# Moving the token-major projection of layer 2 out of the opening stage and into the RWKV stage

## Chip, cores and metric

The kernel runs on one core of a Trainium2 chip. The metric is the device time of one execution in microseconds, smaller is better: 3769.05 us, the median of three runs (3767.85 to 3771.04).

## What is computed

Two blocks follow one another, all in float32, for 1024 tokens of 1024 channels. The change lies in the first block, a stack of two layers of this form:

```
for layer in range(2):
    h = rms_norm(x, norm_g[layer])
    cols = split_columns(h @ w_in[layer])     # 3448 columns: gate 1024, gdn q/k/v 1152,
                                              # gdn a/b 24, mla cq/ckv/kr 352, rwkv r/k/v/wd/ad 896
    y_gdn  = gdn_branch(...)                  # gated delta rule, both directions
    y_mla  = mla_branch(...)                  # attention through low-rank q and kv
    y_rwkv = rwkv7_branch(...)                # RWKV-7 recurrence, both directions, 4 heads of 64
    x = x + (concat(y_gdn, y_mla, y_rwkv) * silu(cols['gate'])) @ w_out[layer]
```

The columns `gdn a/b` and `mla` together are 376 wide (24 + 352). They are the only ones that later stages want token-major: tokens on the partitions, in the buffer tm_hbm of 1024 x 376. The change is about when these 376 columns are computed.

## The kernel before

Each layer runs as a row of stages; between two stages all engines meet at a barrier. Within a stage each engine (TensorE "PE", VectorE "DVE", ScalarE "ACT", GpSimd "POOL", and SyncE "SP", which only issues DMAs) has a program of its own, in the order written by hand; steps wait on counters of other engines' steps (`VEC`, `ACT`, `PE`, `POOL`) and on DMA counters. An instruction that waits holds up everything behind it on its engine or queue. Layer 1 is `L == 0`, layer 2 is `L == 1`; in the trace the buffers of layer 2 have `_again` in their names.

**Opening stage** (lines 246 to 736). The normalised, transposed input hT (8 slices of 128 channels x 1024 tokens) is projected onto the 896 RWKV columns in seven blocks (`project`, L413), shifted and mixed on DVE (`mix`), and the values are turned token-major (`turn_values`, L453; copies L552 and L735). The first TM_NOW = 120 of the 376 columns are projected here token by token tile (`narrow`, L399, eight tiles of 8 matmuls, copy L519, store L314). In layer 1 that is woven into the normalisation at the start; in layer 2 the eight tiles stand at the end of PE's program, two of them between the value transposes. hT is stored to hT_hbm meanwhile, and SP ends the stage by waiting for its stores.

**RWKV stage** (lines 738 to 1435). hT's space is reused, and tokens are processed in 8 chunks of 128.
- The *front* (L1025 to L1029) prepares chunks 0 to 3, one cycle of the loop each. On PE: `pairs(s, 0..3)` (L864, each four products of 64 x 128 by 64 x 256), then `keys(s)` (L874, transposes). On DVE: `decays` (scans L1223, L1226), `masks` for each pair (L1244, L1245), `keys` (L1233 to L1235). On ACT: `decays` (L1098 to L1104), `take_out(s, 0)` after the mask of pair 1, `take_out(s, 1)` after the mask of pair 3 (L1112 to L1116), then the copy `keys` (L1121). The results of `pairs` and `keys` take turns in two pairs of PSUM banks, so `pairs(s+1, 1)` waits for ACT's copy of `keys(s)`.
- Then DVE inverts 32 x 32 blocks of the four chunks in 60 short steps (`inverses`, L1283 to L1295), using the scratch rank1. PE in the meantime runs `late_columns(0..6)` (L904): the other TM_LATE = 256 token-major columns, one tile of 128 tokens at a time, with weights late_w and a tile of hT reloaded from hT_hbm into one of two buffers late_h. ACT copies each out (L1127), SP stores it (L1403) and reloads the buffer (L1389).
- `join` (L1005) puts the inverses together: 128 small products (L1011), the first half of the last tile (`last_tile`, L894, four of eight matmuls), 128 small products (L1020), the second half. Then the recurrence over chunks starts (`keys_on_state`, L921), and chunks 4 to 7 are prepared beside it, with a second inversion whose idle PE time is filled with gate columns (`fill`).
- SP issues in this order at the start: masks, decays and keys of chunk 0 (L1371, L1375), late_w (L1393), the hT tiles 0 and 1 (L1389), then the decays and keys of chunks 1 to 5, each after its buffer is free, then the late tiles' reloads and stores.

On PE each float32 matmul shows as two instructions, so a tile of eight matmuls is x16.

Of the kernel before, what the change touches and what calls it, by code (L numbers as in the profile page):

```python
# [29 lines left out]
P = 128  # L30
DEPTH, DM, SEQ = 2, 1024, 1024
# [105 lines left out]
def build(nc, io, values):  # L137
    with ExitStack() as ctx:
# [97 lines left out]
        for L in range(DEPTH):  # L236
# [5 lines left out]
            with ExitStack() as st:  # L242
# [4 lines left out]
                with ExitStack() as st2, nc.Block() as block:  # L247
                    wt = sbuf(st2, "w_tm", [P, KD, TM_NOW])
# [6 lines left out]
                    tm_out = sbuf(st2, "tm_out", [P, 2, TM_NOW])  # L255
# [28 lines left out]
                    def narrow_bank(t):  # L284
                        return 2 + t % 2 if L == 0 else t % 2
# [8 lines left out]
                    def _(sp):  # L294
# [36 lines left out]
                        else:  # L331
                            layer_params()
                            low_rank_weights()
                            narrow_weights()
# [33 lines left out]
                        if L:  # L368
                            token_tiles_out()
                        for n in range(2):  # L370
                            sp.wait_ge(*DMA[f"tm_out{n}"])
                            if n < ND:
                                sp.wait_ge(*DMA[f"dec_out{n}"])
                            sp.wait_ge(*DMA[f"bb_out{n}"])
# [4 lines left out]
                    def _(pe):  # L379
# [11 lines left out]
                        def narrow(t):  # L391
                            if L == 0:
                                pe.wait_ge(*VEC[f"h{t}_1"])
                            if t >= 2:
                                pe.wait_ge(*ACT[f"tm{t - 2}"])
                            elif L:
                                pe.wait_ge(*ACT[f"proj6_{t}"])
# [85 lines left out]
                        if L:  # L483
                            pe.wait_ge(*DMA["w_tm"])
                            narrow(0)
# [3 lines left out]
                        if L:  # L489
                            narrow(1)  # L490
# [4 lines left out]
                        if L:  # L495
                            for t in range(2, NT):
                                narrow(t)

                    @block.scalar
                    def _(act):  # L500
# [85 lines left out]
                        if L:  # L586
                            narrow(0)
                        values(1, 5, 0, 3)
                        if L:
                            narrow(1)  # L590
                        values(1, 6, 3, 7)
                        if L:
                            for t in range(2, NT):
                                narrow(t)
# [143 lines left out]
                with ExitStack() as st2:  # L738
# [11 lines left out]
                    fo = sbuf(st2, "fo_w", [P, 2, REST])  # L750
# [13 lines left out]
                    rank1 = sbuf(st2, "rank1_w", [P, 256])  # L764
# [5 lines left out]
                    late_w = hflat[:, 6144:8192].rearrange("p (k n) -> p k n", k=KD)  # L770
                    late_h = [hflat[:, 8192:9216].rearrange("p (k n) -> p k n", k=KD),
# [54 lines left out]
                    TURNS += [f"late{n}" for n in range(NT - 1)] + ["pc0_0", "pc0_1", "of0_0", "of0_1"]  # L826
# [10 lines left out]
                    begin("rw_chunk")  # L837
                    with nc.Block() as block:
                        @block.tensor
                        def _(pe):  # L840
# [45 lines left out]
                            def last_tile(b, k0, k1):  # L886
                                name, h, w = (("late", late_h[1], late_w), ("fill", fh[:, 1], fw))[b]
                                if k0 == 0:
                                    pe.wait_ge(*DMA.upto("late_h1" if b == 0 else "fh1", NT // 2))
# [3 lines left out]
                                for k in range(k0, k1):  # L893
                                    q = pe.matmul(ps[:, WB, 0:REST], lhsT=h[:, k, :], rhs=w[:, k, :], start=(k == 0), stop=(k == KD - 1))  # L894
# [3 lines left out]
                            def late_columns(n):  # L898
                                b = claim(f"late{n}")
                                if n == 0:  # L900
                                    pe.wait_ge(*DMA["late_w"])
                                pe.wait_ge(*DMA.upto(f"late_h{n % 2}", n // 2 + 1))
                                for k in range(KD):
                                    q = pe.matmul(ps[:, b, 0:TM_LATE], lhsT=late_h[n % 2][:, k, :], rhs=late_w[:, k, :], start=(k == 0), stop=(k == KD - 1))  # L904
                                q.then_inc(*PE(f"late{n}"))
# [119 lines left out]
                            for s in range(4):  # L1025
                                for em in range(4):
                                    pairs(s, em)
# [3123 lines left out]
```

## Time and profile before

| | |
|---|---|
| time of the runs, median (lowest to highest) | 3769.05 us (3767.85 to 3771.04) |
| time of the profiled execution | 3769.02 us |
| its span, first to last instruction | 3767.2 us |
| PE busy | 3479.3 us (92%) |
| DVE busy | 2253.2 us (60%) |
| ACT busy | 1242.9 us (33%) |
| POOL busy | 282.0 us (7%) |
| granted PE clock, mean | 0.970 |

Times of rows are microseconds from the span's start. "Busy" PE is not PE at its peak, since matmuls are pipelined. The granted clock is the share of full speed (2.4 GHz) that TensorE was given. Brackets at the end of a timeline row tell how long the engine had been idle and what released it.

### The profile page before, as it was taken

What the parts mean: (1) busy time and instruction counts of PE and PEld (TensorE: products, weight loads), DVE (VectorE), ACT (ScalarE), POOL (GpSimd) and SP (SyncE); (2) the same over time, 40 slices, a digit from 0 to 9 for tenths busy, and PEclk for the clock granted to TensorE, in tenths of its full rate; (3) what the DMA queues carried; (4) which work ended last, traced back from release to release, by engine and by line L of the source; (5) the groups of instructions that cost most, each with busy time, mean ns of one, the idle gap of its engine ahead of it and who ended that gap; (6) DMA issues with size and microseconds to landing.
All of it is one profiled execution on the core that took longest, in us unless ns stands there. A gap on an engine that the chain in (4) does not pass through costs nothing. (4 is left out here: it accounts for less than half of the span.)

```text
span 3767.2 us, 65830 instructions
## 1 busy us (share of the span) xinstructions
PE 3479.3 (92%) x27928; PEld 2122.7 (56%) x27928; DVE 2253.2 (60%) x3987; ACT 1242.9 (33%) x2181; POOL 282.0 (7%) x233
## 2 busy tenths in 40 slices
PE   7788988989999888888989998999999997999999
PEld 4367436676644467545766644666666664444444
DVE  3575467876652476457976754476666667433453
ACT  3353354534431254254634532121221221321002
POOL 0010100000000010000000000222222221000000
PEclk9899999999999999999999998999999998999999
DMA  4334112220053323312220042111111102213221
GB/s 168 106 88 137 53 34 84 78 102 11 10 188 111 100 88 100 95 43 79 80 105 9 10 151 82 35 46 40 46 46 40 45 18 84 84 50 112 89 95 45
DMA packets 302163, 281.51 MB, mean 75 GB/s; under 512 B 18208, under 2 KB 274592, under 8 KB 301872
## 3 DMA queue, kind: packets, MB, share of 16 engines
q1 hardware_dynamic: 301872, 277.30, 22.9%
q8 instruction: 222, 3.64, 0.4%
q14 instruction: 69, 0.57, 0.0%
HBM read 203.93 MB, written 73.33 MB: 74 GB/s over the span
## 5 line engine op out<-in xcount | busy, mean ns | idle before, releaser
L3456 DVE SCALAR_TENSOR_TENSOR cv<-glu,params,cv 128x1024 f32<-128x1024 f32 x240 | 361.0, 1504 | 6.4
L1492 PE MATMUL ps<-hT,w_cols 128*128 128x512 f32 x576 | 253.5, 600 | 8.1 <-PEq L160 8.1
L413 PE MATMUL ps<-hT,w_cols 128*128 128x512 f32 x448 | 196.0, 595 | 1.6 <-PEq L160 1.6
L1492 PEld LDWEIGHTS ps<-hT,w_cols 128*128 128x128 f32 x576 | 110.5, 192 | 146.3 <-issue 144.3
L3752 PE MATMUL ps<-hT,wr 128*128 128x512 f32 x360 | 161.7, 593 | 0.0
L413 PEld LDWEIGHTS ps<-hT,w_cols 128*128 128x128 f32 x448 | 84.3, 190 | 109.1 <-issue 109.1
L3432 POOL TENSOR_TENSOR Sp<-Sp,Rp 128x520 f32<-128x520 f32 (+1 forms) x56 | 88.5, 1580 | 565.5 <-DVE W L3473 565.5
L3215 PE MATMUL ps<-hT,w_f 128*128 128x347 f32 x384 | 116.2, 462 | 5.3 <-DMA w_f<-in_w_in 5.3
L3230 PE MATMUL ps<-w_i,hT 128*128 128x128 f32 x1024 | 120.7, 278 | 0.0
L3230 PEld LDWEIGHTS ps<-w_i,hT 128*128 128x128 f32 x1024 | 116.1, 192 | 2.2 <-issue 1.6
L3752 PEld LDWEIGHTS ps<-hT,wr 128*128 128x128 f32 x360 | 68.5, 190 | 86.0 <-issue 86.0
L3215 PE MATMUL ps<-hT,w_glu_a 128*128 128x347 f32 x384 | 114.2, 456 | 0.4 <-ACT sgb L3396 0.4
L3222 PE MATMUL ps<-hT,w_g 128*128 128x512 f32 x256 | 114.1, 599 | 0.0
L3215 PE MATMUL ps<-hT,w_glu_b 128*128 128x347 f32 x384 | 113.4, 454 | 0.0
L3069 PE MATMUL ps<-w_out,mT 128*128 128x512 f32 x256 | 113.4, 602 | 0.0
L3069 PE MATMUL ps<-w_out_again,mT_again 128*128 128x512 f32 x256 | 113.1, 601 | 0.0
L3222 PE MATMUL ps<-hT,w_q 128*128 128x512 f32 x256 | 111.2, 593 | 0.0
L3752 PE MATMUL ps<-combos_even,sums_of_w 128*128 128x512 f32 x240 | 107.9, 592 | 0.0
L3215 PEld LDWEIGHTS ps<-hT,w_f 128*128 128x128 f32 x384 | 73.0, 192 | 44.8 <-DMA w_f<-in_w_in 5.7
L2576 PE MATMUL ps<-kT_again,qT_again 96*128 96x512 f32 x192 | 95.8, 624 | 1.9 <-PEq L160 1.9
L3838 ACT COPY kept_sums<-ps 128x512 f32<-128x512 f32 x46 | 26.9, 585 | 210.6 <-PE ps L3752 210.4
L3435 POOL TENSOR_TENSOR Rp<-Rp 128x520 f32<-128x520 f32 (+1 forms) x56 | 94.2, 1683 | 4.4
(930 smaller groups left out, 7147.7 us busy)
## 6 DMA issues: line engine op xcount, KB each, us to landing
w_cols<-in_w_in SPq DMA_DIRECT2D x32, 512.0 KB, 3.9
wr<-in_w_in SPq DMA_DIRECT2D x24, 512.0 KB, 5.2
hT_hbm<-hT SPq DMA_DIRECT2D x2, 4096.0 KB, 13.9
hT<-hT_hbm SPq DMA_DIRECT2D x2, 4096.0 KB, 15.4
fh<-hT_hbm SPq DMA_DIRECT2D x16, 512.0 KB, 4.7
fh_again<-hT_hbm SPq DMA_DIRECT2D x16, 512.0 KB, 4.6
x<-in_x SPq DMA_DIRECT2D x8, 512.0 KB, 8.4
ahead<-kb_hbm SPq DMA_DIRECT2D x16, 256.0 KB, 3.4
```

What stands on the lines that cost most here:

```text
L413: q = pe.matmul(ps[:, proj_bank(n, b), :], lhsT=wc[:, n % 3, k, :], rhs=hT[:, k, P + b * 512:P + (b + 1) * 512], start=(k == 0), stop=(k = ...
L1492: q = pe.matmul(ps[:, proj_bank(n, b), :], lhsT=wc[:, n % 3, k, :], rhs=hT[:, k, P + b * 512:P + (b + 1) * 512], start=(k == 0), stop=(k = ...
L2576: q = pe.matmul(ps[:, SCORES + 2 * (j % 2) + b, :], lhsT=qT[:, h, t * P:(t + 1) * P], rhs=kT[:, h, b * 512:(b + 1) * 512], start=True, sto ...
L3069: q = pe.matmul(ps[:, sum_bank(t, b), :], lhsT=mT[:, t % 2, k, :], rhs=wo[:, k, 512 * b:512 * (b + 1)], start=(k == 0), stop=(k == KD - 1))
L3215: q = pe.matmul(ps[:, BANK_X + b, 0:LONG], lhsT=wt[n][:, k, :], rhs=hT[:, k, T0 + b * LONG:T0 + (b + 1) * LONG], start=(k == 0), stop=(k = ...
L3222: q = pe.matmul(ps[:, bank + b, :], lhsT=wt[n][:, k, :], rhs=hT[:, k, P + b * 512:P + (b + 1) * 512], start=(k == 0), stop=(k == KD - 1))
L3230: q = pe.matmul(ps[:, BANK_X + b, (t % 3) * P:(t % 3 + 1) * P], lhsT=hT[:, k, t * P:(t + 1) * P], rhs=wt["i"][:, k, :], start=(k == 0), st ...
L3432: pool.tensor_tensor(S4[:, :, 0, :], S4[:, :, 0, :], R4[:, :, 1, (1 << k) - 1:1 << k].broadcast_to([P, n, 1 << k]), ALU.mult).then_inc(*PO ...
L3435: pool.tensor_tensor(R4[:, :, 1, :], R4[:, :, 1, :], R4[:, :, 0, (1 << k) - 1:1 << k].broadcast_to([P, n, 1 << k]), ALU.mult).then_inc(*PO ...
L3456: vec.scalar_tensor_tensor(out=cv[:, h % 2, :], in0=src, scalar=w, in1=cv[:, h % 2, :], op0=ALU.mult, op1=ALU.add).then_inc(*VEC(f"tap{h}_ ...
L3752: q = pe.matmul(ps[:, to, :], lhsT=a[:, k, :], rhs=b[:, k, :], start=(start and k == 0), stop=(k == 3), skip_group_check=True)
L3838: act.copy(sn[:, n // 2, :], ps[:, bank(j, "a"), :]).then_inc(*ACT(f"s{n}_{j}"))
```

## The change

- Layer 2, opening: no `narrow` tiles, no weights, copies or stores for them.
- Layer 2, RWKV stage: late_w, the tiles and their stores are 376 columns wide instead of 256.
- The first EARLY tiles (two in layer 2, one in layer 1) are computed in the front, not in the inversion: the first half of tile n (four matmuls) after `keys(n+1)`, the second half between `pairs(n+2, 1)` and `pairs(n+2, 2)`; ACT copies tile n between the two `take_out` of chunk n+2; SP reloads and stores for tile n after the loads of chunk n+3 and ahead of those of chunk n+4. These tiles go to PSUM banks WB and SB, outside the two turning pairs.
- late_h[0] and rank1 move into the buffer w_cols, since late_w now reaches to where late_h[0] was.

The diff, cut to its core:

```diff
@@ -245,14 +245,16 @@
-wt = sbuf(st2, "w_tm", [P, KD, TM_NOW])
+if L == 0:
+    wt = sbuf(st2, "w_tm", [P, KD, TM_NOW])
...
-tm_out = sbuf(st2, "tm_out", [P, 2, TM_NOW])
+if L == 0:
+    tm_out = sbuf(st2, "tm_out", [P, 2, TM_NOW])
@@ -331,7 +333,6 @@
-narrow_weights()
@@ -365,10 +366,9 @@
-if L:
-    token_tiles_out()
...
-    sp.wait_ge(*DMA[f"tm_out{n}"])
+    if L == 0:
+        sp.wait_ge(*DMA[f"tm_out{n}"])
@@ -480,21 +477,13 @@
 turn_values(0, 7, 4, 8)
-if L:
-    pe.wait_ge(*DMA["w_tm"])
-    narrow(0)
 pe.wait_ge(*VEC[f"mixed{V1}_0"])
...
 turn_values(1, 5, 0, 3)
-if L:
-    narrow(1)
 pe.wait_ge(*VEC[f"mixed{V1}_1"])
...
 turn_values(1, 4, 7, 8)
-if L:
-    for t in range(2, NT):
-        narrow(t)
@@ -583,15 +572,8 @@
-if L:
-    narrow(0)
...
-if L:
-    narrow(1)
...
-if L:
-    for t in range(2, NT):
-        narrow(t)
@@ -747,7 +729,10 @@
-fo = sbuf(st2, "fo_w", [P, 2, REST])
+NOW = 0 if L else TM_NOW
+LATE = TM_W - NOW
+EARLY = 2 if L else 1
+fo = sbuf(st2, "fo_w", [P, 2, max(REST, LATE)])
@@ -761,14 +746,14 @@
-rank1 = sbuf(st2, "rank1_w", [P, 256])
+rank1 = wflat[:, 1536:1792]
...
-late_w = hflat[:, 6144:8192].rearrange("p (k n) -> p k n", k=KD)
-late_h = [hflat[:, 8192:9216].rearrange("p (k n) -> p k n", k=KD),
+late_w = hflat[:, 6144:6144 + KD * LATE].rearrange("p (k n) -> p k n", k=KD)
+late_h = [wflat[:, 512:1536].rearrange("p (k n) -> p k n", k=KD),
@@ -823,7 +808,7 @@
-TURNS += [f"late{n}" for n in range(NT - 1)] + ["pc0_0", "pc0_1", "of0_0", "of0_1"]
+TURNS += [f"late{n}" for n in range(EARLY, NT - 1)] + ["pc0_0", "pc0_1", "of0_0", "of0_1"]
@@ -834,7 +819,10 @@
-                    begin("rw_chunk")
+                    def late_bank(n):
+                        return WB + n if n < EARLY else WB if n == NT - 1 else pair_of_banks(f"late{n}")
+
+                    begin(f"rw_chunk{L}")
@@ -886,23 +874,27 @@
+        if b == 0:
+            pe.wait_ge(*ACT["late0"])
...
-        q = pe.matmul(ps[:, WB, 0:REST], lhsT=h[:, k, :], rhs=w[:, k, :], start=(k == 0), stop=(k == KD - 1))
+        q = pe.matmul(ps[:, WB, 0:(LATE, REST)[b]], lhsT=h[:, k, :], rhs=w[:, k, :], start=(k == 0), stop=(k == KD - 1))
...
-def late_columns(n):
-    b = claim(f"late{n}")
-    if n == 0:
-        pe.wait_ge(*DMA["late_w"])
-    pe.wait_ge(*DMA.upto(f"late_h{n % 2}", n // 2 + 1))
-    for k in range(KD):
-        q = pe.matmul(ps[:, b, 0:TM_LATE], lhsT=late_h[n % 2][:, k, :], rhs=late_w[:, k, :], start=(k == 0), stop=(k == KD - 1))
-    q.then_inc(*PE(f"late{n}"))
+def late_columns(n, k0=0, k1=KD):
+    b = late_bank(n) if n < EARLY else claim(f"late{n}")
+    if k0 == 0:
+        if n == 0:
+            pe.wait_ge(*DMA["late_w"])
+        pe.wait_ge(*DMA.upto(f"late_h{n % 2}", n // 2 + 1))
+    for k in range(k0, k1):
+        q = pe.matmul(ps[:, b, 0:LATE], lhsT=late_h[n % 2][:, k, :], rhs=late_w[:, k, :], start=(k == 0), stop=(k == KD - 1))
+    if k1 == KD:
+        q.then_inc(*PE(f"late{n}"))
@@ -1023,11 +1015,17 @@
 for s in range(4):
-    for em in range(4):
-        pairs(s, em)
+    pairs(s, 0)
+    pairs(s, 1)
+    if 2 <= s < EARLY + 2:
+        late_columns(s - 2, KD // 2, KD)
+    pairs(s, 2)
+    pairs(s, 3)
     keys(s)
+    if 1 <= s < EARLY + 1:
+        late_columns(s - 1, 0, KD // 2)
 values_in(0)
-for n in range(NT - 1):
+for n in range(EARLY, NT - 1):
     late_columns(n)
@@ -1124,12 +1122,12 @@
-act.copy(fo[:, n % 2, :], ps[:, pair_of_banks(f"late{n}") if n < NT - 1 else WB, 0:TM_LATE]).then_inc(*ACT(f"late{n}"))
+act.copy(fo[:, n % 2, 0:LATE], ps[:, late_bank(n), 0:LATE]).then_inc(*ACT(f"late{n}"))
...
-act.copy(fo[:, n % 2, :], ps[:, pair_of_banks(f"fill{n}") if n < NT - 1 else WB, 0:REST]).then_inc(*ACT(f"fill{n}"))
+act.copy(fo[:, n % 2, 0:REST], ps[:, pair_of_banks(f"fill{n}") if n < NT - 1 else WB, 0:REST]).then_inc(*ACT(f"fill{n}"))
@@ -1177,9 +1175,11 @@
     take_out(s, 0)
+    if 2 <= s < EARLY + 2:
+        late_columns(s - 2)
     take_out(s, 1)
     keys(s)
-for n in range(NT - 1):
+for n in range(EARLY, NT - 1):
     late_columns(n)
@@ -1390,17 +1390,23 @@
                             loads(0)
-                            sp.dma_start(late_w[:, :, :], w_rows(w_in[:, COL_AB + TM_NOW:COL_RW])).then_inc(*DMA("late_w"))
+                            sp.dma_start(late_w[:, :, :], w_rows(w_in[:, COL_AB + NOW:COL_RW])).then_inc(*DMA("late_w"))
                             late_tile(0)
                             late_tile(1)
-                            for s in range(1, 6):
-                                loads(s)
-                            for n in range(NT):
+
+                            def late_out(n):
                                 if n + 2 < NT:
...
                                 sp.wait_ge(*ACT[f"late{n}"])
-                                sp.dma_start(tm_hbm[n * P:(n + 1) * P, TM_NOW:TM_W], fo[:, n % 2, :]).then_inc(*DMA(f"fo{n % 2}"))
+                                sp.dma_start(tm_hbm[n * P:(n + 1) * P, NOW:TM_W], fo[:, n % 2, 0:LATE]).then_inc(*DMA(f"fo{n % 2}"))
+
+                            for s in range(1, 6):
+                                loads(s)
+                                if 3 <= s < EARLY + 3:
+                                    late_out(s - 3)
+                            for n in range(EARLY, NT):
+                                late_out(n)
                             for s in range(NT):
```

## Rows read from the trace of the kernel before

**Rows 1.** Windows: layer-2 front; length, busy of PE, PEld, DVE, ACT, POOL (x), PEclk, DMA, GB/s

```profile
1305.00:1361.00 56.00, 33.11 (x201) 25.20 (x202) 38.57 (x79) 31.78 (x85) 15.83 (x22) 0.73 0.44 125
```

**Rows 2.** Timeline, end of the layer-2 opening: start, duration, engine, line, x, [idle]

```profile
1285.49 1.04 PE L453 MATMUL ps<-consts,rw_again 128*128 128x128 f32 x8
...
1290.79 10.88 PE L399 MATMUL ps<-w_tm_again,hT 128*128 128x120 f32 x96
...
1304.62 0.33 SPq L1391 DMA_DIRECT2D rwm_again<-in_consts  x1
```

**Rows 3.** Timeline, end of the layer-1 opening

```profile
154.59 1.36 PE L453 MATMUL ps<-consts,rw 128*128 128x128 f32 x11
...
159.45 0.33 SPq L1391 DMA_DIRECT2D rwm<-in_consts  x1
```

**Rows 4.** Timeline, loads at the start of the layer-2 RWKV stage

```profile
1307.05 0.65 SPq L1393 DMA_DIRECT2D hT<-in_w_in  x1
...
1312.14 3.22 SPq L1371 DMA_DIRECT2D ahead_again<-dec_hbm  x2
...
1319.06 1.37 DVE L1223 TENSOR_TENSOR_SCAN ahead_again<-consts,ahead_again 128x128 f32<-128x128 f32 x4 [3.75 <-DMA ahead_again<-dec_hbm]
```

**Rows 5.** Windows: the same stretch

```profile
1307.00:1318.75 11.75, 3.77 (x16) 2.55 (x16) 4.47 (x8) 1.44 (x5) 3.42 (x4) 0.54 1.10 320
```

**Rows 6.** Timeline, layer-2 front, cycle of chunk 2

```profile
1340.42 0.87 SPq L1371 DMA_DIRECT2D ahead_again<-dec_hbm  x2
...
1341.74 4.68 PE L864 MATMUL ps<-KR_w_again,rw_again 64*128 64x256 f32 x24 [2.14 <-ACT KBt_w_again L1121]
...
1343.85 0.43 DVE L1244 TENSOR_TENSOR rw_again<-ps,rwm_again 128x256 f32<-128x256 f32 x1 [1.53 <-PE ps L864]
...
1347.95 1.72 ACT L1112 ACTIVATE w_cols<-rw_again 32x128 f32<-32x128 f32 x4
...
1350.73 1.01 ACT L1121 COPY KBt_w_again<-ps 128x1024 f32<-128x1024 f32 x1
```

**Rows 7.** Windows: before and in that cycle

```profile
1339.75:1341.50 1.75, 0.00 (x0) 0.00 (x0) 1.72 (x6) 1.70 (x4) 0.00 (x0) 1.00 0.68 202
1342.00:1345.00 3.00, 3.00 (x16) 2.45 (x15) 1.47 (x3) 1.07 (x5) 2.60 (x4) 0.50 0.34 91
```

**Rows 8.** Timeline, layer-1 front, cycle of chunk 3

```profile
206.87 2.00 PE L864 MATMUL ps<-KR_w,rw 64*128 64x256 f32 x16 [2.14 <-ACT KBt_w L1121]
...
208.04 0.43 DVE L1244 TENSOR_TENSOR rw<-ps,rwm 128x256 f32<-128x256 f32 x1 [0.59 <-PE ps L864]
...
214.85 1.01 ACT L1121 COPY KBt_w<-ps 128x1024 f32<-128x1024 f32 x1
```

**Rows 9.** Line L1371, decay loads of all chunks: time to landing

```profile
DMA to landing us min/median/max: 2.2/2.9/6.5
```

**Rows 10.** Timeline, late tiles in the layer-2 inversion

```profile
1359.06 3.72 PE L904 MATMUL ps<-hT 128*128 128x256 f32 x16
...
1362.81 0.37 ACT L1127 COPY fo_w_again<-ps 128x256 f32<-128x256 f32 x1 [0.88 <-PE ps L904]
...
1367.35 3.69 PE L904 MATMUL ps<-hT 128*128 128x256 f32 x16 [1.12 <-DMA hT<-hT_hbm]
```

**Rows 11.** Timeline, layer-2 join

```profile
1384.27 1.97 DVE L1294 STREAM_TRANSPOSE w_cols<-Zl_w_again 128x1024 f32<-128x1024 f32 x1
...
1387.80 1.53 PE L1011 MATMUL ps<-w_cols 32*32 32x32 f32 x95
...
1390.36 2.00 PE L894 MATMUL ps<-hT,yo_w_again 128*128 128x256 f32 x8
...
1396.14 0.69 PE L921 MATMUL ps<-Zc_w_again,KR_w_again 64*64 64x64 f32 x32
```

**Rows 12.** Timeline, layer-1 inversion and join

```profile
238.17 1.97 DVE L1294 STREAM_TRANSPOSE w_cols<-Zl_w 128x1024 f32<-128x1024 f32 x1
...
241.54 2.00 PE L1011 MATMUL ps<-w_cols 32*32 32x32 f32 x128
```

More of the change, by code:

```diff
@@ L284, in narrow_bank @@
                     def narrow_bank(t):
-                        return 2 + t % 2 if L == 0 else t % 2
+                        return 2 + t % 2
                     def half(b):
@@ L391, in narrow @@
                         def narrow(t):
-                            if L == 0:
-                                pe.wait_ge(*VEC[f"h{t}_1"])
+                            pe.wait_ge(*VEC[f"h{t}_1"])
                             if t >= 2:
                                 pe.wait_ge(*ACT[f"tm{t - 2}"])
-                            elif L:
-                                pe.wait_ge(*ACT[f"proj6_{t}"])
                             for k in range(KD):
@@ L1420, in _ @@
                                         sp.wait_ge(*ACT[f"fill{n}"])
-                                        sp.dma_start(gate_hbm[n * P:(n + 1) * P, 2 * FILL:DM], fo[:, n % 2, :]).then_inc(*DMA(f"fo{n % 2}"))
+                                        sp.dma_start(gate_hbm[n * P:(n + 1) * P, 2 * FILL:DM], fo[:, n % 2, 0:REST]).then_inc(*DMA(f"fo{n % 2}"))
                                 if s == 4:
```

## The prediction, made before the changed kernel ran

> **What bounds the kernel now.** I read the page's busy shares first, then the layer-2 stages that the change touches with the timeline, then windows over single stretches for the granted clock and DMA.
>
> The end of layer 2's opening is bound by PE alone. After the last projection the value transposes and the `narrow` tiles run back to back; six of the eight tiles, 96 instructions, take 10.88 us, and the next stage's first instruction comes at 1304.62 [rows 2]. DVE and ACT have nothing but small copies there.
>
> The front of the RWKV stage is different: PE is busy 33.11 of 56 us, at a mean granted clock of 0.73 [rows 1]. First it is held by DMA: DVE waits 3.75 us for chunk 1's decays, queued behind late_w and two tiles of hT [rows 4], while the engines move 320 GB/s [rows 5]. Then it is held by a ring: ACT's copy of `keys` releases `pairs(s, 1)`; its mask releases `take_out(s, 0)`; the mask of pair 3 releases `take_out(s, 1)`; then comes the next copy. In chunk 2 the ring starts at 1341.74, take_out 1 at 1347.95 and the copy at 1350.73, 8.99 us after the start [rows 6]. The clock was 1.00 while PE idled before it and 0.50 once it worked [rows 7], so the first mask began 2.11 us after its products. In layer 1's chunk 3 it began after 1.17 us, and the copy came at 7.98 us [rows 8]: a half-speed ring costs 1.0 us.
>
> In the inversion PE is the later one: the transpose that completes the inverse starts at 1384.27 and lasts 1.97, to 1386.24, but the join starts at 1387.80, behind the seventh late tile [rows 11].
>
> **The change part by part.**
>
> *Tail of the opening, layer 2.* Without `narrow` this tail is that of layer 1: from the first transpose to the next stage's first DMA 159.45 - 154.59 = 4.86 us [rows 3], against 1304.62 - 1285.49 = 19.13 us [rows 2]. **-14.3 us.** What is late next is the last value mix on DVE and its transposes, as in layer 1. The removed copies, weight load and stores lay beside PE's work, but for the last copy and store, which are inside the 19.13.
>
> *A wider late_w.* 120 more columns are 0.49 MB, ahead of chunk 1's decays on SP. At 320 GB/s [rows 5] that is 1.5 us, straight onto DVE's wait. Bounds: 0 (as many rows as before, only longer, if the row is what costs) to 2.5 us (late_w to DVE's start moves 2.4 MB in 12.0 us, so 200 GB/s [rows 4]). I take **+1.5**, since the engines are saturated. The Trainium skill speaks against the change here: "Trainium Kernel Development and Optimization", Key Constraints, says that all issuing queues share the same 16 DMA engines. "DMA: Bandwidth & Descriptors", Specifications, has a fabric ceiling of 435 GB/s; by it the same bytes would be an estimated 1.1 us.
>
> *Price of a tile.* Sixteen 256-column instructions take 3.72 us [rows 10], eight 2.00 [rows 11]: 0.215 each and a tail of 0.3. 120 columns cost 0.113 [rows 2]. In proportion 376 columns cost 0.31: a tile 5.0 us instead of 3.4, a half 2.5 instead of 1.7.
>
> *Halves after `keys`.* They fall where PE had nothing (the idle 1339.75 to 1341.50 [rows 7] and some before). 2.5 us fit, with `pairs(s+1, 0)` behind them, before the copy of `keys` releases pair 1. Cost 0, and PE no longer idles before the ring, so I expect the ring at full clock.
>
> *Halves between pairs 1 and 2.* These are on the ring: pairs 2 and 3, hence take_out 1, wait behind them. From the full-speed ring (7.98), plus 2.5, less 0.4 by which DVE came late to pair 2 anyway (its mask of pair 1 lasts beyond that), the copy is at 10.1 against 8.99: **+2.2** for layer 2's two cycles. Bounds per cycle: +0.5 (more slack) to +3.5 (the half at half clock, 5.0 us). In layer 1, with 1.7: 9.3 against 7.98 to 8.99; I take **+0.5**. ACT's copy of a tile (0.37 us at 256 columns [rows 10]) fits into its wait for pair 3's mask, where PE makes it wait anyway.
>
> *SP.* `late_out(0)` now stands ahead of chunk 4's loads. Before, those decays were issued at 1340.42, 1.3 us before the ring [rows 6]. Now SP waits for ACT's tile copy, about 5.8 us into the ring, then issues a store; with 2.2 to 2.9 us to landing [rows 9] the decays arrive at 8.7 to 9.4. DVE wants them at about 8.6 in layer 2 (hidden, as the next ring starts at 11) and 7.8 in layer 1: **+0.3** there, 0 to 1.5 in each. Layer 2's second `late_out` delays only chunk 5, which nobody awaits.
>
> *Inversion, layer 2.* Five tiles of 5.0 instead of seven of 3.4 plus waits for hT (1.12 us before the third tile [rows 10], and so at the fifth and seventh). Tiles 2 and 3 are reloaded early, and a reload fits beside a 5.0 us tile. PE needs 25 us from about where it started (1359.06), DVE ends 27.2 us after that: the join starts 0.1 after the inverse instead of 1.56. **-1.5.**
>
> *Join, layer 2.* Both halves of the last tile are on the path to L921 (8.34 us from the join's start [rows 11]); each grows by 0.8: **+1.6** (0.8 if the first half has cover).
>
> *Layer 1.* Six tiles in the inversion: PE ends some 4 us before the inverse is complete (240.14), and the join starts at 240.2 instead of 241.54 [rows 12]: **-1.3**. But PE then idles longer than before the slow ring of rows 7. I expect the clock at half in this join; its small products are bound by issue, the 1.7 us halves by the array: **+1.3** (0 to 3.4). In layer 2 PE idles 2 us there; half that risk: **+0.6** (0 to 5). The Trainium skill, "TensorE: Matmul & The Clock Gate", Loop structure matters more than you think, warns of the same thing: PE left waiting between bursts goes cold. By it neither -1.5 nor -1.3 is free.
>
> Moving rank1 and late_h[0] costs nothing: same memory, and w_cols has no other user in those columns of the stage.
>
> Sum: -14.3 + 1.5 + 2.2 + 0.5 + 0.3 - 1.5 + 1.6 - 1.3 + 1.3 + 0.6 = **-9.1 us**. The profiled execution took 3769.02 us (span 3767.2, so 1.8 around it), equal to the median of 3769.05: 3759.9.
>
> **The rivals.**
>
> *A smaller gain through waits* (chance 0.19): late_w at its upper bound (+1.0 more), chunk 4's decays landing 3 us later than I think in both layers (+1.3 each beyond what is hidden). For: a landing took up to 6.5 us [rows 9]. Against: only one reload and one store are in flight then. Time 3763.5.
>
> *The inserted halves meet half clock* (0.10): +2.5 in each of layer 2's cycles, +1.7 in layer 1's and +1.3 in the joins. For: rows 7 show 0.50 just there. Against: PE is now busy beforehand. Time 3767.9.
>
> *The clock is better than I think* (0.14): no drop before either join (-1.9), and one more ring of chunks 0 and 1 at full speed (-1.0). Time 3757.
>
> *Slower: the inversion becomes PE-bound at half clock* (0.02). If the clock stayed at 0.50 there, five tiles would take 50 us against 27.2, and layer 1's six 41 against 27: +37, to some 3797. It decides once a tile costs over 27.2 / 5 = 5.4 us, and eats the whole gain at (27.2 + 9.1) / 5 = 7.3 us. Against: a PE that works without a break.
>
> *It doesn't shorten the opening* (0.02): SP's remaining waits for stores end the stage as late as before. Then +5.2, 3774. Against: rows 3, with the same stores.
>
> **How the numbers follow.** The forecast's chance is 0.53, with its own range 3757.5 to 3762. A measurement of this kernel can tell 0.2%, 7.5 us: the border is 3761.5. Of the forecast 0.45 lies below it; with the better clock, and a sixth of the smaller gain, faster has 0.62; same 0.34; slower 0.04. The range 3755.8 to 3765 takes in the smaller gain and most of the better clock and leaves out half clock and both slow cases, 0.18 in all with the tails.
>
> **What would show it.** Right: about 4.9 us from L453 to the next stage in layer 2; DVE's wait for chunk 1's decays near 5.2 us; the rings of chunks 2 and 3 in layer 2 at clock 1.00 and copies 10 us after their starts; joins 0.1 us behind the inverse, with clock 0.50 in layer 1; L921 9.9 us after L1011 in layer 2. Wrong: 0.50 in the rings with halves, a DVE wait for L1371 over 1 us in chunk 4, or a join behind its last tile.

## The result and the profile after

**Time.** The changed kernel takes 3755.61 us, the median of five executions (3750.25 to 3758.0), beside 3769.33 for the kernel before (3767.85 to 3771.04, five). The ratio is 0.9962, with a 95% interval of 0.9948 to 0.9977: faster, by 13.7 us or 0.4%. The forecast was 3759.9 with a range from 3755.8, so the median lies just outside, on the good side. The repeats below show what the extra 4 us were.

The profiled execution took 3755.61 us, with a span of 3753.8. The page's busy shares hardly change (the head of the page; PE had 92% of a longer span before):

```profile
span 3753.8 us, 65550 instructions
PE 3472.7 (93%) x27800; PEld 2099.2 (56%) x27800; DVE 2253.4 (60%) x3987; ACT 1241.3 (33%) x2173; POOL 282.0 (8%) x233
```

What the change does is seen only stage by stage. The end of layer 2's opening, in the timeline (start, duration, engine, line, operation, count, and in brackets idle time and what ended it), answers to [rows 2]:

```profile
1286.16 1.36 PE L450 MATMUL ps<-consts,rw_again 128*128 128x128 f32 x11
1289.10 0.77 PE L450 MATMUL ps<-consts,rw_again 128*128 128x128 f32 x5 [1.58 <-DVE rw_again L615]
1291.13 0.33 SPq L1391 DMA_DIRECT2D rwm_again<-in_consts  x1
```

The transposes (L453 before, L450 now) no longer have tiles behind them: 1291.13 - 1286.16 = 4.97 us where 19.13 stood, so -14.16.

The loads at the start of layer 2's RWKV stage, in the timeline, answer to [rows 4]:

```profile
1293.56 0.78 SPq L1393 DMA_DIRECT2D hT<-in_w_in  x1
1299.49 3.47 SPq L1371 DMA_DIRECT2D ahead_again<-dec_hbm  x2
1307.11 1.38 DVE L1223 TENSOR_TENSOR_SCAN ahead_again<-consts,ahead_again 128x128 f32<-128x128 f32 x4 [5.77 <-DMA ahead_again<-dec_hbm]
```

DVE's wait for chunk 1's decays has grown from 3.75 to 5.77 us, and its scan comes 15.98 us after the stage's first instruction instead of 14.44: +1.54. (The other 0.48 us of the longer wait are DVE's own: it was done with chunk 0's scan that much earlier.)

The ring of chunk 2, in the timeline, answers to [rows 6]:

```profile
1328.83 1.14 PE L852 MATMUL ps<-KR_w_again,rw_again 64*128 64x256 f32 x8 [0.72 <-ACT KBt_w_again L1119]
1329.89 2.79 PE L895 MATMUL ps<-hT,w_cols 128*128 128x376 f32 x8
1332.62 2.00 PE L852 MATMUL ps<-KR_w_again,rw_again 64*128 64x256 f32 x16
1333.80 0.42 DVE L1244 TENSOR_TENSOR rw_again<-ps,rwm_again 128x256 f32<-128x256 f32 x1 [2.51 <-PE ps L852]
1334.85 1.01 SPq L1371 DMA_DIRECT2D ahead_again<-dec_hbm  x2
1338.30 1.37 DVE L1223 TENSOR_TENSOR_SCAN ahead_again<-consts,ahead_again 128x128 f32<-128x128 f32 x4 [0.67 <-DMA ahead_again<-dec_hbm]
1339.11 1.01 ACT L1119 COPY KBt_w_again<-ps 128x1024 f32<-128x1024 f32 x1
1340.26 1.14 PE L852 MATMUL ps<-KR_w_again,rw_again 64*128 64x256 f32 x8 [0.43 <-ACT KBt_w_again L1119]
```

The late half (L895) stands between pair 1 and pairs 2 and 3, and DVE waits 2.51 us for the latter. Then the decays come 0.67 us late, since SP issues them only after the tile's store. From ring to ring it is 11.43 us where it was 10.15. Windows over this ring, the next, PE's last idle time before the join, and the join (columns as in [rows 1]):

```profile
1328.83:1340.26 11.43, 10.47 (x56) 6.61 (x57) 7.65 (x16) 8.08 (x21) 2.61 (x4) 1.00 0.44 127
1340.26:1350.57 10.31, 9.78 (x78) 6.75 (x79) 6.36 (x13) 7.22 (x21) 3.17 (x5) 1.00 0.40 113
1372.50:1375.80 3.30, 1.72 (x6) 0.74 (x4) 3.09 (x9) 0.47 (x1) 0.00 (x0) 1.00 0.32 111
1375.88:1385.20 9.32, 9.32 (x273) 6.56 (x274) 4.60 (x10) 4.36 (x9) 0.00 (x0) 1.00 0.04 13
```

PE is now busy 10.47 of 11.43 us, at a granted clock of 1.00 in all four, where [rows 7] had 0.50. The inversion and join of layer 2, in the timeline, answer to [rows 10, 11]:

```profile
1363.95 5.22 PE L895 MATMUL ps<-hT,yo_w_again 128*128 128x376 f32 x16
1369.00 5.22 PE L895 MATMUL ps<-hT,w_cols 128*128 128x376 f32 x16
1373.90 1.92 DVE L1294 STREAM_TRANSPOSE w_cols<-Zl_w_again 128x1024 f32<-128x1024 f32 x1
1375.88 2.00 PE L1003 MATMUL ps<-w_cols 32*32 32x32 f32 x128 [1.66 <-DVE w_cols L1294]
1377.81 2.79 PE L884 MATMUL ps<-hT,yo_w_again 128*128 128x376 f32 x8
1382.47 2.79 PE L884 MATMUL ps<-hT,yo_w_again 128*128 128x376 f32 x8
1385.19 0.69 PE L913 MATMUL ps<-Zc_w_again,KR_w_again 64*64 64x64 f32 x32
```

Tiles follow each other every 5.05 us with no wait for hT. The join starts 0.06 us after DVE's transpose ends, and takes 9.31 us instead of 8.34. Layer 1's join, in the timeline, answers to [rows 12], with windows before it, over its low clock, and after:

```profile
240.23 1.90 DVE L1294 STREAM_TRANSPOSE w_cols<-Zl_w 128x1024 f32<-128x1024 f32 x1
242.19 2.00 PE L1003 MATMUL ps<-w_cols 32*32 32x32 f32 x128 [3.58 <-DVE w_cols L1294]
244.12 3.07 PE L884 MATMUL ps<-hT,yo_w 128*128 128x256 f32 x8
249.05 1.99 PE L884 MATMUL ps<-hT,yo_w 128*128 128x256 f32 x8
250.98 0.69 PE L913 MATMUL ps<-Zc_w,KR_w 64*64 64x64 f32 x32
```

```profile
238.00:242.93 4.93, 1.35 (x57) 0.93 (x59) 4.62 (x11) 0.37 (x1) 0.00 (x0) 1.00 0.21 68
242.93:246.34 3.41, 3.41 (x95) 2.97 (x85) 2.15 (x6) 2.89 (x5) 0.00 (x0) 0.50 0.02 5
246.34:251.00 4.66, 4.66 (x144) 3.68 (x142) 1.71 (x4) 1.45 (x4) 0.00 (x0) 1.00 0.01 4
```

PE was busy 1.35 of 4.93 us ahead of the fall to 0.50; the first half of the last tile then takes 3.07 us and the second, at 1.00, 1.99.

Layer 1's rings of chunks 2 and 3 answer to [rows 8]: the start of chunk 2's in the kernel before, then the timeline after the change, and a window over its low clock:

```profile
196.88 4.69 PE L864 MATMUL ps<-KR_w,rw 64*128 64x256 f32 x24 [2.14 <-ACT KBt_w L1121]
```

```profile
197.00 1.13 PE L852 MATMUL ps<-KR_w,rw 64*128 64x256 f32 x8 [1.46 <-ACT KBt_w L1119]
198.07 1.99 PE L895 MATMUL ps<-hT,w_cols 128*128 128x256 f32 x8
207.64 1.13 PE L852 MATMUL ps<-KR_w,rw 64*128 64x256 f32 x8 [2.15 <-ACT KBt_w L1119]
```

```profile
208.80:212.21 3.41, 2.88 (x14) 2.55 (x16) 2.34 (x5) 2.41 (x9) 3.10 (x5) 0.50 0.19 52
```

The late half (L895) lies in chunk 2's ring, which takes 10.64 us from ring to ring where it took 9.99. The fall to 0.50 is in chunk 3's ring, which holds no half.

**Where the difference lies.** Between the two profiled executions the span fell by 13.4 us. The opening's tail gives -14.16; layer 2's RWKV stage, from its first instruction to L913 (L921 before), takes 94.06 instead of 91.52, +2.54; layer 1's takes 91.27 instead of 89.79, +1.48. That is -10.1. The other 3.3 us lie in stages that the change doesn't touch: +0.3 by layer 1's RWKV stage, -1.1 between the two RWKV stages, -2.5 behind the second.

### The profile page after: what moved, and what is told of

Read it like the earlier page. It is cut to its first block and busy times, and to the rows that moved or that the text cites. A ratio compares the mean times of both kernels' runs of the same rounds, so it can differ in the third digit from the quotient of the medians.

```text
span 3753.8 us, 65550 instructions
## 1 busy us (share of the span) xinstructions
PE 3472.7 (93%) x27800; PEld 2099.2 (56%) x27800; DVE 2253.4 (60%) x3987; ACT 1241.3 (33%) x2173; POOL 282.0 (8%) x233
## 5 line engine op out<-in xcount | busy, mean ns | idle before, releaser
L2582 PE MATMUL ps<-kT_again,qT_again 96*128 96x512 f32 x192 | 95.4, 621 | 2.2 <-PEq L160 2.2
```

Source lines behind the costliest of these rows:

```text
L2582: q = pe.matmul(ps[:, SCORES + 2 * (j % 2) + b, :], lhsT=qT[:, h, t * P:(t + 1) * P], rhs=kT[:, h, b * 512:(b + 1) * 512], start=True, sto ...
```

## The experiments

Four jobs ran. In each the kernels shared a chip and the executions of the kernel before. "Difference" is the mean of the executions less that of the kernel before, with its standard error; the ratio stands with its 95% interval.

| kernel | median us (executions) | difference | ratio |
|---|---|---|---|
| e1 after | 3757.71 (11) | -7.5 ± 1.7 | 0.998 [0.997, 0.999] |
| e2 layer 2 only | 3759.44 (12) | -7.3 ± 1.8 | 0.998 [0.9969, 0.9991] |
| e3 layer 1 only | 3768.23 (11) | +1.5 ± 2.1 | 1.0007 [0.9995, 1.0018] |
| e4 tail only | 3754.74 (5) | -14.4 ± 2.3 | 0.9962 [0.9948, 0.9976] |
| e5 no front tiles in layer 2 | 3767.08 (11) | -2.5 ± 1.9 | 0.9993 [0.9983, 1.0004] |
| e6 weights later | 3758.89 (10) | -10.3 ± 1.7 | 0.9973 [0.9959, 0.9987] |
| e7 weights and outputs later | 3760.98 (9) | -10.3 ± 1.8 | 0.9973 [0.9962, 0.9984] |
| e8 clock kept up | 3755.65 (7) | -12.5 ± 2.2 | 0.9966 [0.9954, 0.9978] |
| e9 after | 3759.18 (12) | -8.3 ± 1.9 | 0.9979 [0.9969, 0.999] |
| e10 one front tile in layer 2 | 3760.16 (11) | -6.4 ± 1.1 | 0.9981 [0.9973, 0.999] |
| e11 outputs later | 3753.33 (5) | -14.2 ± 0.9 | 0.9963 [0.995, 0.9976] |
| e12 after | 3757.09 (12) | -9.3 ± 1.6 | 0.9972 [0.9962, 0.9982] |
| e13 outputs later | 3757.32 (12) | -9.4 ± 1.8 | 0.9974 [0.9962, 0.9986] |
| e14 layer 2 only, outputs later | 3760.29 (12) | -6.9 ± 1.7 | 0.998 [0.9969, 0.9991] |

Medians of the kernel before: 3766.97 (29 executions, e1 to e4), 3769.12 (27, e5 to e8), 3766.48 (23, e9 to e11), 3766.82 (28, e12 to e14).

**The changed kernel again, three times** (e1, e9, e12; no edit).

> The changed kernel itself, beside the next three on the same chip. Theory A (the ledger of the prediction, corrected by the trace of after: layer 1's RWKV stage about +1 to +3, layer 2 about -11 to -12) gives -9 to -11 us. Theory B (some 3 to 5 us more come from stages that the change doesn't touch, because they now start at other moments against the changes of the granted clock) gives -12 to -15 us, with rows of untouched stages shifted by more than those of the changed ones.

> The changed kernel once more, beside the kernel before on the same chip. Theory A (the sum of the prediction holds on average, -9, with single executions of both kernels several microseconds either side of their means, by where TensorE's clock is low): the mean of its executions lies 7 to 11 us below that of the kernel before. Theory B (the true effect is the -13.7 of the first five executions, and the second set's -8 was the outlier): 12 to 15 below.

> The changed kernel a last time, as the yardstick of the two that run beside it. Theory A (mean effect -9 to -10, spread by the clock): 8 to 11 us below the kernel before. Theory B (the effect is -13.7): 12 to 15 below.

The three give -7.5, -8.3 and -9.3; weighted by executions they give -8.4 over 35, and with the first five (3755.2 on average against 3769.5, -14.3) -9.1 over 40, each with an error of about 1. So the effect is near what the sum said, and the first comparison was lucky on both sides: the first five of the changed kernel lay 3.5 us below its other 35, and those of the kernel before 1.7 us above its other 107. Executions of one kernel differ with the mean granted clock that the record of each gives (levels with fewer than three executions of either kernel are left out):

| granted clock | before, beside the experiments: mean us (executions) | after | difference |
|---|---|---|---|
| 0.967 | 3773.6 (8) | 3765.3 (3) | -8.3 |
| 0.968 | 3769.5 (22) | 3761.7 (5) | -7.8 |
| 0.969 | 3768.6 (31) | 3759.8 (9) | -8.8 |
| 0.970 | 3765.3 (27) | 3756.5 (8) | -8.8 |
| 0.971 | 3763.9 (10) | 3754.6 (11) | -9.3 |

At equal clock the difference is 8 to 9 us; across the clocks each kernel moves by 10. Four of the first five executions had 0.971. Two profiled executions of the changed kernel show the same thing: the first had clock 0.971 and span 3753.8, e9 had 0.966 and 3766.5. Windows over a stretch between the RWKV stages, of the first and then of e9:

```profile
300.00:1250.00 950.00, 875.33 (x8026) 538.36 (x8023) 588.95 (x1284) 382.98 (x682) 16.89 (x16) 0.97 0.25 82
```

```profile
300.00:1250.00 950.00, 879.53 (x8040) 541.21 (x8039) 584.39 (x1282) 382.66 (x686) 17.89 (x18) 0.96 0.25 81
```

From L913 of layer 1 (250.98; 252.80) to the first instruction of layer 2's RWKV stage (1291.13; 1298.70), one kernel, e9 loses 5.8 us; PE worked at 0.50 for 64.1 us of that stretch, against 43.6 in the first. All sixteen traces show the same behind layer 2's L913, where their code is alike: that stretch lasts 2367.7, 2365.7 and 2365.9 us in the three in which PE worked least at 0.50 (63.6, 64.3 and 65.5 us), and 2374.9 and 2374.4 in the two in which it worked most so (82.0 and 82.4). The low clock doesn't meet the same work each time: in layer 1's RWKV stage the first fall came 1.3 us after the stage's start in the first profile and 1.9 in e9. The Trainium skill, "TensorE: Matmul & The Clock Gate", What's actually happening, says that what watches TensorE's activity runs on by itself and isn't reset when a kernel starts; the traces agree, as the falls come at other moments of the same work in each execution.

**Only layer 2, only layer 1, only the tail** (e2, e3, e4).

```diff
-EARLY = 2 if L else 1
+EARLY = 2 if L else 0                # e2: no front tile in layer 1
```

e3 is the kernel before with the front tile of layer 1 alone (EARLY = 0 if L else 1, NOW = TM_NOW in both layers, narrow kept). e4 is the kernel before without narrow in layer 2, so 120 columns of its token-major projection are left out, and nothing else is changed.

> No early tile in layer 1, all of the change in layer 2. Theory A: layer 1 as before, so -9.9 by the prediction's terms for layer 2 (-9.1 less the +0.8 of layer 1), -11 to -12 by the trace of after. The join of layer 1 starts 1.4 us behind the inverse as before and at full clock. Theory B: -9 to -15, whatever the clock gives the untouched stages.

> The early tile in layer 1 alone, layer 2 as before. Theory A: +0.8 us (+0.5 ring, +0.3 late decays, -1.3 earlier join, +1.3 join at half clock); the trace of after has +1.7 at the end of the join. Rival: the early tile pays, -1 us or better.

> Leaves out the 120 columns (gdn a/b and 96 of the latent ones) in layer 2 altogether, so what layer 1 left in the buffer is used for them; the RWKV stage is as before. It measures the tail of the opening alone: by the prediction -14.3 us, by the trace of after -14.2. If the total is 2 us or more away from -14.2, the rest comes from stages that start at another moment and do the same work (theory B).

e4 shows the gross gain by itself, 14.4; its tail lasts 4.97 us too (1289.48 to 1294.45). e3, at +1.5 ± 2.1, agrees with layer 1's part, forecast at +0.8; its rival, a gain of 1 us, is not excluded. e2 was expected at -9.9 by the prediction's terms and at -11 to -12 by the trace; -7.3 ± 1.8 is less gain than either, by 1.4 and 2 times its error or more.

**Fewer tiles in the front of layer 2** (e5, e10).

```diff
-EARLY = 2 if L else 1
+EARLY = 0 if L else 1                # e5
+EARLY = 1                            # e10
```

> The wide projection stays (376 columns behind the RWKV projection in layer 2), but no tile of it is done in the front of layer 2: all seven lie inside the inverse. Theory A (the two tiles in the front cost their own time there and are needed, since the inverse of layer 2 has room for about five tiles of 5.06 us): the rings of chunks 2 and 3 give back 1.3 us each, the opening keeps its -14.2, but the inverse's chain of tiles becomes 7 x 5.06 = 35.4 us where 25.3 us stand now; VectorE's end of the inverse then waits, and the join starts 6 to 9 us later. Net against the changed kernel +4 to +6, that is about 3763 beside 3767 for the kernel before. Theory B (the tiles in the front only fill pauses of TensorE that exist anyway, and the inverse's pauses are as good): the same time as the changed kernel, about 3758.

> One tile in the front in layer 2 instead of two, so six of 376 columns in the inverse. Theory A (the inverse of layer 2 has room for five tiles of 5.06 us and VectorE's part of it ends with the fifth): the ring of chunk 3 gives back 1.3 us, the sixth tile puts the join of the state 3 to 5 us behind VectorE's last transposition, net 2 to 4 us above the changed kernel: half way to the kernel with no tile in the front. Theory B (there is room for a sixth, since the chain of tiles starts 2 us ahead of the inverse): the join starts within 1 us of VectorE's last transposition, and the time is 1 us below the changed kernel's.

The timeline of e5, end of layer 2's inversion:

```profile
1375.85 5.24 PE L895 MATMUL ps<-hT,yo_w_again 128*128 128x376 f32 x16
1375.94 1.97 DVE L1294 STREAM_TRANSPOSE w_cols<-Zl_w_again 128x1024 f32<-128x1024 f32 x1
1380.97 5.29 PE L895 MATMUL ps<-hT,w_cols 128*128 128x376 f32 x16
1386.19 2.00 PE L1003 MATMUL ps<-w_cols 32*32 32x32 f32 x128
```

And of e10:

```profile
1377.66 1.96 DVE L1294 STREAM_TRANSPOSE w_cols<-Zl_w_again 128x1024 f32<-128x1024 f32 x1
1377.67 5.22 PE L895 MATMUL ps<-hT,w_cols 128*128 128x376 f32 x16
1382.82 2.00 PE L1003 MATMUL ps<-w_cols 32*32 32x32 f32 x128
```

DVE is done at 1377.91 in e5, and the join waits for the seventh tile until 1386.19, 8.3 us more; with six tiles it waits 3.2. The stage up to L913 takes 99.6 us with no front tile, 97.5 with one, and 94.1 to 95.4 with two (five profiles of the same code in this layer; 95.9 at most in all eleven with two). The tiles in the front are what makes the rest fit; theory A of both. For e5 the time says so too. For e10 it is the trace alone: 1.9 ± 1.9 us above e9 does not tell the theories apart.

**Order of the loads** (e6, e7).

```diff
 loads(0)
-sp.dma_start(late_w[:, :, :], ...).then_inc(*DMA("late_w"))
-late_tile(0)
-late_tile(1)
...
     loads(s)
+    if s == 1:
+        sp.dma_start(late_w[:, :, :], ...).then_inc(*DMA("late_w"))
+        late_tile(0)
+        late_tile(1)
```

e7 adds the edit of e11 below.

> In both layers the weights of the late columns and the late tiles' inputs are issued behind chunk 1's loads instead of ahead of them. Theory A (VectorE's wait for chunk 1's decays, 4.7 us in layer 1 and 5.77 us in layer 2, is the queue standing ahead of these loads, and all of it is the late columns' weights): the decays of chunk 1 land before VectorE asks, the span from the stage's first load to the second scan shortens by 3 to 4.5 us a layer, and the time is 7 us below the changed kernel, about 3750. Theory B (the bytes must come through before chunk 2's loads in any case, since the queue runs at about 320 GB/s all through): the wait moves from chunk 1's decays to chunk 2's, and the time is within 1.5 us of the changed kernel's.

> As the kernel with the weights behind chunk 1's loads, and each early tile's copy to memory is issued one chunk later, behind the next chunk's loads. Theory A (the copy out waits on SyncE for ScalarE's eviction, and the decays of the next chunk are queued behind it, 0.67 to 0.88 us of VectorE's waits): a further 1 to 1.5 us less than with the weights alone, about 3749. Theory B (VectorE's next wait is on TensorE's products, which end no earlier): the same time as with the weights alone.

The timeline of e6, DVE's scans of chunks 1 and 2 in layer 2 and SP's loads for chunk 2:

```profile
1303.39 1.85 DVE L1223 TENSOR_TENSOR_SCAN ahead_again<-consts,ahead_again 128x128 f32<-128x128 f32 x4
...
1309.78 3.60 SPq L1371 DMA_DIRECT2D ahead_again<-dec_hbm  x2
...
1317.45 1.37 DVE L1223 TENSOR_TENSOR_SCAN ahead_again<-consts,ahead_again 128x128 f32<-128x128 f32 x4 [3.92 <-DMA ahead_again<-dec_hbm]
```

Chunk 1's scan comes 10.24 us after the stage's start with no wait, instead of 15.98 with 5.77. But chunk 2's comes at 24.30 with a wait of 3.92, where it stood at 25.80 with none, and chunk 3's at 33.91 instead of 34.90. Of 5.7 us gained, 1.0 is left two chunks on; in e7, with the same edit, chunk 3's scan comes at 35.97, later than without it. Up to L913 the stage takes 94.7 and 95.1 us, so nothing is left there. The weights now stand ahead of chunk 2's loads, and between the two scans (1303.39 to 1317.40) the DMA engines are busy 0.95 of the time: the wait has moved with the bytes, theory B. Whether their place in the queue or the full engines hold chunk 2 is not told apart. All loads of this stage are issued by SP, so what the Trainium skill, "Trainium Kernel Development and Optimization", Key Constraints, says of several issuing queues is shown by no run here. In the times nothing is seen of the edit (-10.3 for both e6 and e7, in the job whose kernel before ran highest).

**Copies to memory one chunk later** (e11, e13, e14).

```diff
-if 3 <= s < EARLY + 3:
-    late_out(s - 3)
+if 4 <= s < EARLY + 4:
+    late_out(s - 4)
```

e14 has EARLY = 2 if L else 0 besides.

> The changed kernel with each early tile's copy to memory issued behind the next chunk's loads. Theory A (VectorE's wait for the decays behind that copy, 0.88 us in layer 1 and 0.67 us in layer 2, is time on the path): both waits are gone, the inverse starts 0.5 to 0.9 us earlier in each layer, and the time falls by about 1 us, less than these comparisons can tell, so the trace decides. Theory B: TensorE's products, which wait on the same ring, take the wait's place, and the inverse starts no earlier.

> The kernel with the early tiles' copies to memory behind the next chunk's loads once more. In five executions it stood 6 us below the changed kernel of the same job, while its trace showed layer 1's join 2 us earlier and layer 2's no earlier. Theory A (the trace's account holds: it is worth 0 to 2 us): its mean lies 0 to 2.5 us below the changed kernel's. Theory B (it is worth more, in places that the one profile did not show): 4 us or more below.

> The change in layer 2 alone, no tile in the front of layer 1, and the copies to memory of layer 2's two tiles behind the next chunk's loads. Theory A (layer 1's early tile costs 1 to 2 us, since its join starts at half clock with it in every profile so far and at full clock without it; the copies cost 0 to 1 us): 1 to 3 us below the changed kernel. Theory B (the tile in layer 1 costs nothing on average): the same time as the changed kernel, within 1 us.

In the traces of e11 and e13 the waits are gone in both layers. From chunk 3's scan to the next, where they stood, it takes 10.7 us in layer 1 where it took 11.6, and 11.5 in layer 2 where it took 12.3. Layer 1 keeps a part: L913 comes 89.8 and 90.9 us after the stage's start, against 91.3 on average. Layer 2 gives it back by the inversion, which starts 43.5 us after the second scan in both, as in four of the five profiles of the changed code (44.4 in the fifth): theory A in one layer, B in the other. The time of e11, 6 us below e9 in the same job, did not come again; e13 equals e12. Five executions mislead twice in this study, and e11's granted clock was 0.970 to 0.972 in all five. e14 stands 2.4 ± 1.9 us above e12, where its theory A wanted 1 to 3 below and B the same: A is not borne out. No variant is shown to be faster than the changed kernel.

**Products ahead of the join** (e8).

```diff
 for n in range(EARLY, NT - 1):
     late_columns(n)
+for _ in range(3 if L else 6):
+    pe.matmul(ps[:, SB, 0:256], lhsT=ident, rhs=consts[:, 0:256], start=True, stop=True)
 join(0)
```

> The changed kernel with six more products of 256 columns in layer 1 and three in layer 2, whose results nothing reads, ahead of the join of the first state. Theory A (in layer 1 TensorE's clock falls to half just as the join starts, after TensorE idled ahead of it: the granted clock is 1.00 before 242.93 and 0.50 to 246.34, and the first half of the products with the state takes 3.07 us there where it takes 2.0 at the full clock): with TensorE busy ahead of the join the clock stays at 1.00, the join of layer 1 is 1.1 us shorter, and the time about 1 us less. Rival: the clock falls elsewhere or the products delay the join, and nothing or a loss of 1 to 2 us is left.

The window over layer 1's join with the last products ahead of it:

```profile
242.90:252.50 9.60, 8.98 (x278) 7.33 (x277) 6.52 (x11) 4.36 (x9) 0.00 (x0) 1.00 0.05 16
```

The clock stays at 1.00, and from L1003 (244.80) to L913 (252.50) it is 7.70 us, exactly as before the change, instead of 8.79. In the eleven profiles with the tile in layer 1's front and no such products the clock fell to 0.50 in or just ahead of this join, which then took 8.79 to 9.55 us. So the mechanism is shown; the gain of 1 us in the whole is below what seven executions tell.

## Why the prediction came out as it did

Each term beside what the first pair of profiles shows, and beside means over profiles that share the code: with the change, layer 2 from the first, e1, e2, e9 and e12, layer 1 from the first, e1, e3, e5, e9, e10 and e12; without it, layer 2 from the kernel before, e3 and e4, layer 1 from the kernel before, e2, e4 and e14.

| term | forecast | first pair | means |
|---|---|---|---|
| tail of the opening | -14.3 | -14.16 | -14.16 |
| layer 2: start to second scan | +1.5 | +1.54 | +2.2 (16.23 - 14.06) |
| layer 2: second scan to inversion | +2.2 | +1.59 | +2.7 (43.67 - 40.95) |
| layer 2: inversion to join | -1.5 | -1.56 | -1.25 (25.31 - 26.56) |
| layer 2: join | +1.6 | +0.97 | +1.26 (9.32 - 8.06) |
| layer 2: clock risk | +0.6 | 0 | in the above |
| layer 1: start to join | -0.5 | +0.39 | +0.34 (82.24 - 81.90) |
| layer 1: join | +1.3 | +1.09 | +1.35 (9.11 - 7.76) |
| all other stages | 0 | -3.3 | |
| sum | -9.1 | -13.4 | -7.6; timed -9.1 ± 1 |

The "second scan" is DVE's scan of chunk 1's decays, and "inversion" its first transpose (L1283).

**The step that failed** is the last one: setting the sum on one measured time, with a range built from cases of the change alone ("How the numbers follow"). The prediction took the profiled execution and three agreeing times (within 3.2 us) as the kernel's time, and put every stage but the opening and the RWKV stage at nothing, with no spread. Executions of one kernel span 3756.8 to 3783.0 (before) and 3747.5 to 3770.6 (after, 40), along with the clock; a median of five against a median of five is, by that spread, uncertain by some 3 to 4 us even when the effect is exactly as worked out. The first comparison was 5.2 us off the -9.1 of all executions, and 3.3 us of the first profiled pair lie in stages doing the same work. That is luck and not a mechanism of the change, and it carried the median out of the range.

**Luck in the sum as well.** By the means over profiles, layer 2's RWKV stage costs 4.9 us up to L913 where 4.4 were forecast, and layer 1's 1.7 where 0.8 were: -7.6 instead of -9.1. That the timed effect of all 40 executions equals the forecast to 0.1 us is chance, within an error of 1.

**A term that was mis-sized: layer 1's rings.** I gave +0.5 for the half and +0.3 for the late decays. From the second scan to the inversion, layer 1 takes 42.6 us in the profiles with the tile and 41.1 without: +1.5. Chunk 2's ring, which holds the half, takes 10.6 us with it in every profile. Without it, it took 10.0 to 10.1 in the three profiles whose clock fell to 0.50 there, and 9.1 in e14, where it stayed at 1.00. So +0.5 was right against a slow ring and too low against a fast one. The wait on decays was foretold in kind (0.88 us [<-DMA] in the first profile, 0.80 to 1.04 in the other six) but is on the path in full: from scan to scan the ring takes 11.6 to 11.8 us with it, and 10.7 and 10.6 in e11 and e13. In layer 2 it was to be hidden and shows as 0.67 to 0.99 us in the five profiles. Chunk 3's ring then met a clock of 0.50 (208.80 to 212.21), after 2.15 us in which PE idled. Three of the four profiles without the tile met 0.50 there too, so this fall can't be put down to the tile.

**What came as argued.** The tail is layer 1's tail, 4.96 to 4.98 us in every profile without `narrow`. The second scan came later by the bytes at 320 GB/s (+1.54 us); its means are 0.7 higher, between my value and my upper bound of 2.5. A ring with a half runs at 1.00: in all eleven profiles with two tiles in layer 2's front the clock stayed at 1.00 from the first half to the inversion, while in the four with none there it fell to 0.50 in seven of the eight rings of chunks 2 and 3. The join of layer 2 starts right behind the inverse. Its halves cost the forecast 1.6 us beside an undisturbed join (9.32 against 7.70 in e3); the kernel before had 8.34, with a pause of 0.43 us inside, which is most of why the first pair shows only +0.97. A tile costs 5.05 us (5.0 forecast), which decided e5 and e10 at once: 7 x 5.05 against 27 us of room.

**Rivals.** Smaller gain through waits: in part, as the decays of chunk 1 came later than forecast on average and those of chunk 4 were late, but neither by the amounts of that rival. Clock better: one more ring at full speed came true in the first pair (chunk 1's, 9.13 us instead of 10.07), full speed in the join only in layer 2. There the clock fell in one of thirteen joins of the new width (e6, 10.99 us instead of 9.32); in layer 1 it fell in all eleven profiles with the tile in the front and nothing ahead of the join, and in none of the four without. Half clock on the inserted halves: not met; they ran at 1.00 in both layers, in all fourteen profiles that have them (one at 0.99). PE-bound inversion at half clock: absent, the clock was 1.00 throughout. An unshortened opening: refuted by e4.

**Open.** The means of the parts sum to -7.6, the times to -9.1 ± 1 (-8.4 by the repeats alone); three profiles without the change scatter by 3.6 us in layer 2's stage (91.5, 87.9, 89.5), so this gap is not settled. Behind layer 2's L913, in the same code, the five profiles with the change average 2369.6 us and the three without 2371.4, which would fill it; they also had less and more work at 0.50, and eight profiles don't show that the change is why. Nor is it settled whether layer 1's front tile costs anything. The traces say +1.7 over the stage. The times say +1.5 ± 2.1 (e3), -0.3 ± 2.3 (e1 against e2) and -2.5 ± 2.1 (e13 against e14), together about -0.4 ± 1.2: they lean against it and don't refute it.

## What to carry to other kernels

Before forecasting a gain of a few microseconds, ask how far executions of the kernel itself lie apart, and put that into the range: where TensorE's clock moves between its levels, three agreeing times don't bound it. Compare kernels at equal granted clock, or by the stage lengths of several profiles, and trust a stage's length over the total when the rest does the same work.

Work moved from a stage where it stands alone into one with pauses costs what the pauses can't hold: here 14.2 us left, and 2.5 to 4.9 came back in layer 2 through a ring, a queue and a join. Moving a load past another moved the wait here and did not remove it: 5.7 us of a removed wait came back as 3.9 us one chunk later.

## What the runs showed of the hardware that I had not expected

- One kernel on one core varies by 23 us (3747.5 to 3770.6, 40 executions), and by about 10 us for 0.004 of mean granted clock.
- Idle TensorE time ahead of a join costs in the join: 3.6 us idle ahead of layer 1's, then a granted clock of 0.50, and 8.79 instead of 7.70 us. Six products that nothing reads, ahead of it, restored 7.70.
- Work put into a ring with pauses kept the clock up: it fell to 0.50 in seven of eight rings of chunks 2 and 3 in layer 2 without an inserted half, and in none of 22 with one, where PE is busy 10.47 of 11.43 us in the first profile.
